# Squares of two RMS norms: summed on TensorE chunk by chunk instead of added up on VectorE, with the steps around them reordered

**Profile.** One profiled execution on the slowest core, in us unless ns is written; L12 is line 12 of the kernel. 1 busy time (PEld: TensorE's weight loads), 2 busy tenths in 40 slices (PEclk: granted clock), 3 DMA queues, 4 the chain that ended last, 5 costly groups with the idle time before them and its releaser, 6 DMA issues.

```text
span 2067.5 us, 23343 instructions
## 1 busy us (share of the span) xinstructions
PE 1905.5 (92%) x9677; PEld 1385.7 (67%) x9683; DVE 963.9 (47%) x1623; ACT 657.5 (32%) x1137; POOL 87.5 (4%) x70
## 2 busy tenths in 40 slices
PE   6899999899999699999998798999898999999998
PEld 4677777678878434343332388798676787888876
DVE  4786767752453422222222245423555456635643
ACT  4444444442332302020200143322455343222333
POOL 0100000000000000000000000001121200000000
PEclk9999999999999799999999999999898999999999
DMA  9323333243244399999999931352111322243221
GB/s 320 105 78 99 110 98 107 82 163 102 89 149 156 143 407 409 409 409 409 409 409 409 356 100 41 110 169 59 44 61 41 132 93 92 67 134 98 72 88 41
DMA packets 201116, 355.14 MB, mean 172 GB/s; under 512 B 7122, under 2 KB 148530, under 8 KB 200242
## 3 DMA queue, kind: packets, MB, share of 16 engines
q1 hardware_dynamic: 197264, 338.85, 45.3%
q10 hardware_dynamic: 3458, 14.50, 2.0%
q0 software_dynamic: 288, 0.30, 0.1%
HBM read 345.53 MB, written 8.39 MB: 171 GB/s over the span
## 4 chain that ended last, share of the span: by engine, by line
PE 75%; DVE 9%; DMA 6%; ACT 5%; issue 2%; POOL 2%; SPq 0%; ACTq 0%; DVEq 0%; POOLq 0%
PE ps L475 73%; DMA rx<-in_w_exp_down 3%; PE ps L478 2%; POOL tb L2732 1%; DVE small L2094 1%; DMA rx<-in_w_exp_up 1%; DMA ring<-in_w_exp_up 1%; ACT M L1212 1%; DVE wsp1l L1845 1%; DMA md<-in_w_mod 1%; ACT k2h L1212 1%; DVE acc L1854 1%; DVE wsq0l L1845 1%; POOL MH L2732 1%; DVE X L1854 0%
## 5 line engine op out<-in xcount | busy, mean ns | idle before, releaser
L475 PE MATMUL ps<-H,wsq0h 128*128 128x512 f32 x704 | 224.3, 401 | 8.1 <-DVE wsq0l L1845 6.1
L475 PE MATMUL ps<-H,wsp0h 128*128 128x512 f32 x576 | 188.4, 406 | 13.9 <-ACT H L1212 8.0
L475 PE MATMUL ps<-rx,XE 128*64 128x512 f32 x752 | 177.2, 601 | 4.4 <-DMA rx<-in_w_exp_up 3.1
L475 PE MATMUL ps<-H,wsq1h 128*128 128x512 f32 x544 | 173.2, 400 | 6.7 <-DVE wsq1l L1845 6.7
L475 PEld LDWEIGHTS ps<-H,wsq0h 128*128 128x128 f32 x704 | 134.7, 193 | 37.7 <-issue 8.4
L475 PE MATMUL ps<-H,wsq0l 128*128 128x512 f32 x352 | 140.0, 398 | 0.0
L475 PEld LDWEIGHTS ps<-H,wsp0h 128*128 128x128 f32 x576 | 106.7, 193 | 37.5 <-issue 10.2
L1845 DVE TENSOR_TENSOR wsq0l<-ring,wsq0h 128x1024 fp32r<-128x1024 f32 (+2 forms) x72 | 81.4, 1165 | 108.0 <-ACT wsq0h L1212 108.0
L475 PE MATMUL ps<-H,wsp1h 128*128 128x512 f32 x336 | 112.3, 417 | 20.8 <-DVE wsp1l L1845 20.8
L475 PEld LDWEIGHTS ps<-H,wsq1h 128*128 128x128 f32 x544 | 103.6, 192 | 30.1 <-issue 8.9
L475 PE MATMUL ps<-H,wsp0l 128*128 128x512 f32 x288 | 114.6, 398 | 0.0
(11 more groups left out here) (361 smaller groups left out, 3617.0 us busy)
## 6 DMA issues: line engine op xcount, KB each, us to landing
rx<-in_w_exp_gate SPq DMA_DIRECT2D x49, 1024.0 KB, 18.3
rx<-in_w_exp_down SPq DMA_DIRECT2D x46, 1024.0 KB, 18.4
rx<-in_w_exp_up SPq DMA_DIRECT2D x45, 1024.0 KB, 18.5
ring<-in_w_in SPq DMA_DIRECT2D x39, 1024.0 KB, 5.2
ring<-in_w_up SPq DMA_DIRECT2D x20, 1024.0 KB, 5.1
ring<-in_w_exp_up SPq DMA_DIRECT2D x19, 1024.0 KB, 18.5
ring<-in_w_mod SPq DMA_DIRECT2D x18, 1024.0 KB, 6.2
ring<-in_w_exp_down SPq DMA_DIRECT2D x18, 1024.0 KB, 18.5
```

What stands on the lines that cost most here:

```text
L475: return pe.e.matmul(o, l, r, start=start, stop=stop, skip_group_check=True)
```

**Old kernel.**

- time, median of 3 runs (us): 2067.48 (2067.46 to 2069.27)
- profiled execution: its own time / span (us): 2069.27 / 2067.5
- mean granted TensorE clock: 0.963
- PE busy: 1905.5 us, 92% of the span
- DVE (VectorE) busy: 963.9 us, 47%
- ACT (ScalarE) busy: 657.5 us, 32%
- chain that ended last: PE 75%, DVE 9%, DMA 6%, ACT 5%, issue 2%, POOL 2%

**Computes.**

```python
def rms_norm(x, g):
    xf = x.astype(jnp.float32)
    y = xf * lax.rsqrt(jnp.mean(xf * xf, axis=-1, keepdims=True) + EPS)
    return (y * g.astype(jnp.float32)).astype(x.dtype)

def second_block(...):
    h = rms_norm(x, mix_norm_g[layer])
    ...
        x = x + merged @ w_out[layer]
        h2 = rms_norm(x, ffn_norm_g[layer])
        up = h2 @ w_up[layer]
        a, val = up[..., :D_FF], up[..., D_FF:]
        a = causal_depthwise_conv(a, conv_w[layer], conv_b[layer])
        x = x + (jax.nn.gelu(a, approximate=False) * val) @ w_down[layer]
    return rms_norm(x, final_norm_g)
```

**Patch.**

- Norms `x3` (before the feed-forward) and `x4` (the last): VectorE no longer adds the squares up. TensorE sums each of the eight chunks by itself, in eight sets of four matmuls that accumulate in PSUM. For `x3` set c is placed two chunks behind, in the middle of a chunk of the `wo2` slabs; for `x4` just ahead of the output transposes of the chunk.
- VectorE's split of the slab `val 0 0` no longer has its own place ahead of the norm's reciprocal; the general `ahead` in the loop behind the norm does it.
- The norm's row is spread after eight instead of four steps of the first `val` chunk.
- ScalarE: at norm `f` each square follows its own scaled copy; waits of `x3` and `x4` are taken in other places.

```diff
         hold(7, [("a_norm", ("x3", "root"))])
+
+        def sums3(c, k):
+            if k == 3:
+                sums("x3", c, 7, ones[:, 0:1])
+
         for n in (1, 2, 3):
-            lin([("wo2", n)], mh, ml, T, lambda m: [("v_take", ("x3", 2 * n + m))])
+            lin([("wo2", n)], mh, ml, T, lambda m: [("v_take", ("x3", 2 * n + m))],
+                behind=lambda m, k: sums3(2 * n + m - 2, k))
+        sums("x3", 6, 7, ones[:, 0:1])
@@
-        for k in wide(("up", 0, 0), H2h, H2l, T, lambda m: [("v_take", (("up", 0, 0), m))], ready_u):
-            if k == 3:
-                pe.wait_ge(S["v_norm"], ("x3", 6))
-                squares(tba, True)
-        pe.wait_ge(S["a_norm"], ("x3", 7))
-        squares(tbv[1], False).then_inc(*S["pe_norm"].tick("x3"))
+        for _ in wide(("up", 0, 0), H2h, H2l, T, lambda m: [("v_take", (("up", 0, 0), m))], ready_u):
+            pass
+        sums("x3", 7, 7, ones[:, 0:1])
 
         def row3(m, k):
-            if (m, k) == (0, 3):
+            if (m, k) == (0, 7):
                 spread("r3", d2, [("v_norm", "d3")], [("a_norm", "r3")])
+
+        def squares4(c):
+            sums("x4", c, 7, ones[:, 0:1])
+            turn_out(c)
@@
                     if half and n and k == 5:
-                        turn_out(2 * n - 2 + m)
-        pe.wait_ge(S["v_norm"], ("x4", 6))
-        squares(tba, True)
-        turn_out(6)
-        pe.wait_ge(S["a_norm"], ("x4", 7))
-        squares(tbv[1], False).then_inc(*S["pe_norm"].tick("x4"))
-        turn_out(7)
+                        squares4(2 * n - 2 + m)
+        for c in (6, 7):
+            squares4(c)
@@ ScalarE, norm f
             act(H2h[:, c, :], Xv[:, c, :], ACT.Copy, scale=gain[:, c:c + 1]).then_inc(*S["a_put"].tick((name, c)))
-
-        def square_f(c):
-
             if c > 1:
-                ac_.wait_ge(S["pe_norm"], ("f", c - 2))
-            act(tbv[c % 2], Xv[:, c, :], ACT.Square).then_inc(*S["a_norm"].tick(("f", c)))
+                ac_.wait_ge(S["pe_norm"], (name, c - 2))
+            act(tbv[c % 2], Xv[:, c, :], ACT.Square).then_inc(*S["a_norm"].tick((name, c)))
@@
             put_scaled("f", c, [("v_combine", (7, c)), ("pe_down", ("d", 15, 3)), ("v_expert", (15, "u"))], gg)
-            if c:
-                square_f(c - 1)
-        square_f(7)
@@ ScalarE, x3
-                put_scaled("x3", c, [("v_take", ("x3", c)), ("pe_group", final.get(("g1", 3)))], ffng)
-                squares("x3", c, ("x3", c), [("v_rope", (1, 2, 1)), ("v_take", (("g1", 3), 1))])
+                put_scaled("x3", c, [("v_take", ("x3", c)), ("v_rope", (1, 2, 1)), ("pe_group", final.get(("g1", 3)))], ffng)
         ahead(("up", 0, 0))
-        ac_.wait_ge(S["pe_norm"], "x3")
+        ac_.wait_ge(S["pe_norm"], ("x3", 7))
@@
         ac_.wait_ge(S["pe_norm"], ("row", "r3"))
+        ac_.wait_ge(S["v_take"], (("g1", 3), 1))
@@ ScalarE, x4
-                        squares("x4", c, ("x4", 1, c), [("v_conv", ("row", 1, 5, 0))])
+                        ac_.wait_ge(S["v_take"], ("x4", 1, c))
+                        ac_.wait_ge(S["pe_norm"], ("x4", c - 2) if c > 1 else ("x3", 6 + c))
+                        act(tbv[c % 2], Xv[:, c, :], ACT.Square).then_inc(*S["a_norm"].tick(("x4", c)))
@@ VectorE
-                if c:
-                    summed("x3", c - 1)
@@
         lo(slabs["up", 0, 0])
-        lo(slabs["val", 0, 0])
         v.wait_ge(S["a_norm"], ("x3", "root"))
@@
-                        if c:
-                            summed("x4", c - 1)
```

More of the change, by code:

```diff
@@ L1814, in scalar @@
                     for c in (2 * n, 2 * n + 1):
-                        squares("x4", c, ("x4", 1, c), [("v_conv", ("row", 1, 5, 0))])
+                        ac_.wait_ge(S["v_take"], ("x4", 1, c))
+                        ac_.wait_ge(S["pe_norm"], ("x4", c - 2) if c > 1 else ("x3", 6 + c))
+                        act(tbv[c % 2], Xv[:, c, :], ACT.Square).then_inc(*S["a_norm"].tick(("x4", c)))
                         act(Xv[:, c, :], Xv[:, c, :], ACT.Copy, scale=fin2g[:, c:c + 1]).then_inc(*S["a_put"].tick(("out", c)))
-        ac_.wait_ge(S["pe_norm"], "x4")
+        ac_.wait_ge(S["pe_norm"], ("x4", 7))
         act(r34, bank(7, 0, 4), ACT.Sqrt, bias=epst[:, :]).then_inc(*S["a_norm"].tick(("x4", "root")))
```

**After the run.** New time over old: 1.0118, so slower.

| | before | changed |
|---|---|---|
| time, median of 4 runs (us) | 2068.38 (2067.46 to 2069.45) | 2092.6 (2092.1 to 2094.34) |
| ratio, 95% interval | | 1.0118 [1.0101, 1.0136] |
| span of the profiled execution (us) | 2067.5 | 2090.9 |
| mean granted TensorE clock | 0.963 | 0.962 |
| PE / DVE / ACT busy (us) | 1905.5 / 963.9 / 657.5 | 1918.9 / 957.6 / 657.1 |

The change costs 24.2 us, 1.2%, a little more than the top of the predicted range (2092). VectorE lost 6.3 us of busy time and TensorE got 13.4 us more, slow matmuls included. The rest of the loss is time in which TensorE stood idle.

A forecast was written before the change was run, and what follows sets the result against it. TensorE was taken to set the time where the change acts, so its added work and waits count in full: 4.9 + 4.9 + 3.3 - 0.6 + 3.9 + 2.7 - 0.6 = 18.5 us. Forecast 2086.5 us, 8 in 10 between 2081 and 2092.

The forecast's parts named there:

- Sums: TensorE at norms x3 and x4: six more sets each, one set moving the next matmul by 0.81 us; 4.9 us per norm.
- Wait for the first square: Norm x3, after twelve matmuls of `wo2 1`: TensorE waits 3.3 us for chunk 0's square; about 0.6 us of old wait vanishes.
- Split of `val 0 0` behind the diagonal: Behind norm x3: the split follows the diagonal, so `val 0 0` can begin 3.9 us later relative to the diagonal's end.
- Row twelve matmuls later: First `val` chunk: row comes 2.7 us later; convolution, Gelu and split of `up 0 1`, on which TensorE already waited, hang on it.
- Order at norm f: ScalarE's changed order at norm f should cost nothing.
- Tail: End of the kernel: the last tail gains well under 1 us as VectorE's addition goes; 0.6 us taken off the sum.
- The clock behind the waits: TensorE after the longer waits: a lower granted clock could add some us; not in the sum.
- The rival that only work and idle time count, and not the clock: Three waits behind norm x3: filling them with extra matmuls shortens nothing, time stays 2092 to 2093 us; no chance given.
- The prediction's own rival: Sets fall into TensorE's waits, split and row caught up before `up 0 1`: 2066.9 us; faster 0.03, within 0.2% 0.03.

**Why the prediction was right in direction and too small.**

The prediction was 2086.5 us, from 2081 to 2092; the measured time is 2092.6 us against 2068.4 before. The main cause: the change takes additions off VectorE, which had time to spare, and gives TensorE, which had none, twelve more sets of sums and three longer waits, and behind each of these waits TensorE runs at half its clock for a while (granted clock 0.52 to 0.54). Counted from the slab `wo2 1` on, the profiled execution of the changed kernel is 26.3 us longer; the medians differ by 24.2 us, as the starts of `wo2 1` scatter. Of the 26.3 us the sums make about 10.6 us, the longer waits 8.8 us and the lower clock 7.2 us; the shorter tail gives 0.7 us back, and about 0.4 us is left unassigned.

- **Sums, forecast 4.9 us for each of the two norms: nearly right, a little small.** A set of four matmuls delays the next matmul by 0.81 us, the price that the forecast took, but the matmuls behind it come slower too: in the changed kernel two sets start 6.39 us apart (1662.08, 1668.47) with eight groups of three matmuls between them, which take 0.68 us each elsewhere, so a set costs 0.94 us. With the sums kept, the split of `val 0 0` early again, the sets of norm x3 at the ends of their chunks and the row after four steps, the kernel took 2078.59 us; the stretch from `wo2 1` to `val 0 0` was then 5.4 us and that from `up 0 1` to the last matmul with weights 5.2 us longer than before.
- **Wait for the first square, forecast 3.3 us less 0.6 of an old wait: right in kind, 0.5 us too long.** TensorE stood idle for 2.78 us, and the old wait of 0.56 us is gone. With the set moved to the end of its chunk the wait was 0.20 us and the kernel took 2087.32 us.
- **Split of `val 0 0` behind the diagonal, forecast 3.9 us: right.** The wait is 3.83 us; with the split alone put back it was gone and the kernel took 2087.24 us.
- **Row twelve matmuls later, forecast 2.7 us: right.** The wait at `up 0 1` grew from 2.29 to 5.00 us, and was 2.29 us again with the row back after four steps and the split early.
- **Order at norm f, forecast nothing: not tried by itself.** Kernels with the same program up to `wo2 1` reach it up to 5.2 us apart, so a cost under some us there can't be seen.
- **Tail, forecast 0.6 us shorter: right.** It fell from 12.02 to 11.35 us.
- **The clock behind the waits: the step that failed.** The prediction put it at zero in the sum and left "some us" to the range, without a reason or a price. It named only the wait of 2.29 us, behind which the clock held; the same trace has two waits for VectorE, of 2.17 and 2.13 us, that were followed by a granted clock of 0.56 (1637.1 to 1641 us) and 0.62 (1991.2 to 1995.6 us). In the changed kernel, behind the waits of 2.78, 3.83 and 5.00 us the granted clock was 0.52 to 0.54, and matmuls came about 0.43 us apart instead of 0.23. With extra matmuls in the three waits the granted clock stayed at 1.00 and the kernel took 2086.75 us; the stretches that hold them were 3.0, 2.8 and 1.4 us shorter, 7.2 us in the profiled executions and 5.9 us in the medians. Without the 7.2 us the kernel is 19.2 us longer than before from `wo2 1` on, beside 18.5 us in the forecast sum. That they lie so close is in part luck, as the sums were some 0.8 us short and the first wait 0.5 us long.

The Trainium skill, page "TensorE: Matmul & The Clock Gate", section "Part 1: The HAM clock gate", says that "the default state is throttled, and activity releases the throttle". The trace agrees: the granted clock fell to about one half behind idle time, and extra matmuls whose results nobody used held it at 1.00.

The rival that only work and idle time count, and not the clock, gave 2092 to 2093 us for the kernel with its three waits filled by extra matmuls; it took 2086.75 us, so this rival falls. The prediction's own rival, that sums, split and row are hidden in waits or caught up and 2066.9 us remain, did not come: the sums made the stretches longer by 5.4 and 5.2 us even with the longer waits taken out again, and the late split and row showed as waits of 3.83 and 5.00 us.

**What to carry to other kernels.**

Where TensorE sets the time and VectorE is busy for under half of it, a sum of squares over chunks belongs on VectorE, with one reduction on TensorE at the end: here it was 6.3 us of VectorE's time against some 10.6 us of TensorE's. A small step put into the middle of TensorE's stream is dear by the wait for its input, and a wait of some microseconds can cost twice: by its length, and by the matmuls behind it that run at half clock (here 8.8 us and 7.2 us). Look in the trace of the kernel before for waits of that length and for the granted clock behind each of them, not behind one. Before a step is moved in an engine's program, follow who waits for the next steps of that program; here one split and one row, both moved by a few microseconds, cost TensorE 6.5 us of idle time.

**What the hardware showed unexpectedly.**

- Waits of little more than 2 us were followed by a lower clock, but not always. In the kernel before, the granted clock was 0.56 behind a wait of 2.17 us and 0.62 behind one of 2.13 us, while one of 2.29 us left it at 1.00. With the sums kept and the split, the sets and the row in their better places, it was the other way round: the wait of 2.29 us was followed by 0.79 between 1714 and 1722 us, and that of 2.12 us at the head of the last weight product left it at 1.00. So short waits differ in this within one run and from run to run.
- The price of the fall did not follow the length of the wait: 3.0 us behind 2.78, 2.8 behind 3.83 and 1.4 behind 5.00 us. Nor is it fixed for one wait: with only the sets of norm x3 moved to the ends of their chunks the waits of 3.83 and 5.00 us stayed, and the stretch behind the first was 1.2 us shorter than in the changed kernel, that behind the second 1.1 us longer.
- Four matmuls that put out a single column each, recorded as eight, delayed the next matmul of TensorE by 0.81 us at full clock, as much as three and a half matmuls of 512 columns at 0.23 us.
